# Routed experts of a mixture of experts: weights loaded once per expert into a ring of four places, padding rows left out of the gather

## The chip, the cores and the metric

One program on one core of a Trainium2 chip. The metric is device time in microseconds (us), 2496.18 us for the kernel before, the median of three runs (2492.4 to 2507.52). The engines named below are PE (TensorE, matrix products), DVE (VectorE), ACT (ScalarE), POOL (GpSimd) and SP (SyncE, which here only issues DMA). DMA transfers issued by SP run on queue q1, the indirect ones issued by POOL on q0; both queues are served by the same 16 DMA engines.

## What is computed

One layer of a decoder on 1024 tokens of 1024 channels in float32: a token mixer of four branches, a layer norm, and a mixture of experts with a second layer norm. The change lies in the last. The reference, cut to that part:

```
scores = sigmoid(xt @ router_w.T)                 # 64 experts, groups limited, top 6 of them per token
...
n_asg = n_tok * TOP_K                             # 1024 * 6
e_flat = eidx.reshape(-1)
order = jnp.argsort(e_flat)
...
counts = jnp.bincount(e_flat, length=N_EXPERTS)
padded = (counts + MOE_BLK - 1) // MOE_BLK * MOE_BLK          # MOE_BLK = 128
...
def expert_block(args):
    tok, e = args
    h = xpad[tok]
    return (jax.nn.silu(h @ wg[e]) * (h @ wu[e])) @ wd[e]
...
routed = jax.ops.segment_sum(y_rows * row_gate[:, None], row_tok, num_segments=n_tok + 1)[:n_tok]
shared = (jax.nn.silu(xt @ sh_wg) * (xt @ sh_wu)) @ sh_wd
return (routed + shared).reshape(b, s, d)
```

Each expert has a gate and an up matrix of 1024 x 256 and a down matrix of 256 x 1024, 1 MiB each. With the inputs drawn for this case every expert gets at least 22 rows; 53 experts get up to 128 rows (one block) and 11 get more (two blocks), 75 blocks in all for 6144 assigned rows.

## The kernel before

The program runs four stages after each other: the mixers, their merge, the output projection with the router (`project`), and `experts`. The last one begins with the shared expert over eight tiles of 128 tokens (PE, ACT and POOL), while DVE works out the routing: for each expert the number of blocks, and a table (`table`) in on-chip memory with, for each block, its expert and the rank of its first row. Engines read this table into registers (`expert_of`, line 1434).

Then comes the loop over blocks, two blocks per trip, whose number is read from the table. Each engine runs its own copy of the loop, with semaphores between them. For block b:

- DVE compares ranks and builds a one-hot matrix for block b + 4 (`one_hots`, line 1840), after two reads of the table.
- PE multiplies it with `info` (find, line 1601), which gives each row's token and gate; DVE makes indices of that (`rows`, 1854 to 1858).
- POOL gathers the 128 rows of x from device memory (line 1483). A row of padding gets the index 1024 + its row number, a row of zeros.
- PE turns the gathered block (line 1578), ACT copies it out (1676).
- PE multiplies by gate and up weights (up, line 1588), ACT takes the silu (1683), DVE multiplies by up and gate (`hide`, 1871); PE turns the result (1645), ACT copies it (1719), PE multiplies by the down weights (down, line 1660).
- ACT and DVE copy half of the output each (1727, 1887), and POOL adds the 128 rows to `acc` in device memory with an indirect scatter (line 1522). Padding rows go to spare rows of `acc`.

In one body PE does: transposes of the hidden block b, find for b + 3, up for b + 1, turn for b + 2, down for b. The next scatter, the index copy `idx_out` (line 1874) and with it everything that DVE does behind it wait for the landing of the scatter two blocks back.

Weights lie in two places each: `w_gu` (the area `work[1]`) for gate and up, `w_d` for down. Block b uses place b mod 2. SP loads them for every block anew: gate and up of block b + 1 as soon as up of block b - 1 is done (`load_up`, line 1445), down of block b as soon as down of block b - 2 is done (`load_down`, line 1452). PE waits for its own place's semaphore (`w_gu_in`, `w_d_in`). The order on SP is written out: load_up, load_down in turns.

```
            with sp.Fori(0, n) as i:
                for s in range(2):
                    load_up(2 * i + s + 1, 1 - s)
                    load_down(2 * i + s, s)
```

After the loop SP loads the second layer norm's weights and, when the last scatter has landed, the rows of `acc` (line 1468); the norm and the stores follow.

## Time and profile before

| | us |
|---|---|
| median of 3 runs | 2496.18 |
| lowest, highest | 2492.4, 2507.52 |
| the profiled execution | 2503.28 |
| its span in the trace | 2501.2 |

From the page of the profile, busy time and its share of the span, then the slices (each of 62.5 us, a digit is a tenth of the slice) and the first entries of the chain that ended last:

```profile
PE 2313.7 (93%) x9137; PEld 1439.8 (58%) x9138; DVE 970.4 (39%) x2280; ACT 522.6 (21%) x1085; POOL 502.0 (20%) x346
...
PE   7999999999999999689998999999999999999991
...
PEclk8999999999999999899998999999999999999995
DMA  5123112115211100376311489999999999999985
...
DMA 15%; issue 15%; PE 7%; DVE 3%; DVEq 2%; POOLq 0%; POOL 0%; ACT 0%; ACTq 0%
```

### The profile page before, as it was taken

The numbers are of one execution on the slowest core, as the hardware profiler recorded it, in microseconds if no ns is written. First come the engines' busy times: TensorE is split into PE (matmuls) and PEld (weight loads), VectorE is DVE, ScalarE is ACT, GpSimd is POOL, SyncE is SP.
The fourth block names the chain that finished last, engine by engine and source line by source line (L and its number), as shares of the span: only waits on it lengthen the run. The fifth ranks groups of instructions, "written<-read, shape, count | busy, mean of one in ns | idle before, by whom it ended". The sixth has DMA issues, their size and how long they took to land. (4 is left out here: it accounts for less than half of the span.)

```text
span 2501.2 us, 28818 instructions
## 1 busy us (share of the span) xinstructions
PE 2313.7 (93%) x9137; PEld 1439.8 (58%) x9138; DVE 970.4 (39%) x2280; ACT 522.6 (21%) x1085; POOL 502.0 (20%) x346
## 2 busy tenths in 40 slices
PE   7999999999999999689998999999999999999991
PEld 6887777677766666477454444444444444444440
DVE  2884524430555555386336122222222222222225
ACT  2112213331223333210112211111111111111112
POOL 2442222222221100011002312112122122121113
PEclk8999999999999999899998999999999999999995
DMA  5123112115211100376311489999999999999985
GB/s 165 44 84 97 39 51 64 53 43 137 80 60 49 32 15 17 115 231 224 116 51 50 179 292 323 318 306 317 301 312 322 291 312 329 307 317 314 309 279 167
DMA packets 167837, 444.55 MB, mean 178 GB/s; under 512 B 18992, under 2 KB 88913, under 8 KB 138448
## 3 DMA queue, kind: packets, MB, share of 16 engines
q1 hardware_dynamic: 131792, 330.53, 37.1%
q0 software_dynamic: 26752, 96.21, 15.6%
q10 hardware_dynamic: 9216, 16.78, 1.8%
q8 instruction: 49, 0.80, 0.1%
q14 instruction: 28, 0.23, 0.0%
HBM read 367.45 MB, written 75.50 MB: 177 GB/s over the span
## 5 line engine op out<-in xcount | busy, mean ns | idle before, releaser
L1588 PE MATMUL e_bank<-work 128*128 128x512 f32 x1216 | 566.5, 621 | 6.4 <-issue 1.8
L1588 PEld LDWEIGHTS e_bank<-work 128*128 128x128 f32 x1216 | 234.4, 198 | 282.1 <-issue 277.0
L522 PE MATMUL a_bank<-x_hi,w_hi 128*128 128x512 f32 x928 | 379.1, 409 | 9.2 <-DVE x_lo L882 9.2
L522 PE MATMUL a_bank<-x_hi,w_lo 128*128 128x512 f32 x928 | 366.2, 395 | 0.0
L522 PE MATMUL a_bank<-x_lo,w_hi 128*128 128x512 f32 x928 | 365.9, 394 | 0.0
L1522 POOL DMA_INDIRECT acc<-work,idx_out x76 | 119.7, 1575 | 794.2 <-issue 486.4
L1660 PE MATMUL e_bank<-w_d,hid_t 128*128 128x512 f32 x608 | 274.9, 595 | 1.8 <-DVE work L1887 1.8
L1871 DVE SCALAR_TENSOR_TENSOR hidden<-e_bank,row_gate,silu 128x256 f32<-128x256 f32 x76 | 36.8, 484 | 527.9 <-ACT silu L1683 527.9
L522 PEld LDWEIGHTS a_bank<-x_hi,w_hi 128*128 128x128 f32 x928 | 177.8, 192 | 50.5 <-issue 13.7
L522 PEld LDWEIGHTS a_bank<-x_hi,w_lo 128*128 128x128 f32 x928 | 176.8, 191 | 39.4
L522 PEld LDWEIGHTS a_bank<-x_lo,w_hi 128*128 128x128 f32 x928 | 177.6, 191 | 34.6 <-issue 0.5
L469 POOL CAST w_hi<-w_raw 128x1024 fp32r<-128x1024 f32 x56 | 65.4, 1168 | 552.4 <-PE a_bank L522 552.4
L1660 PEld LDWEIGHTS e_bank<-w_d,hid_t 128*128 128x128 f32 x608 | 110.4, 192 | 112.3 <-issue 112.3
L1683 ACT ACTIVATE silu<-e_bank 128x256 f32<-128x256 f32 x76 | 29.1, 383 | 614.7 <-PE e_bank L1588 614.7
L471 POOL TENSOR_TENSOR w_lo<-w_raw,w_hi 128x1024 fp32r<-128x1024 f32 x56 | 145.1, 2592 | 4.6
L1840 DVE TENSOR_TENSOR one_hot<-e_const,pos 128x1024 bf16 x78 | 95.6, 1225 | 106.4 <-issue 106.4
L1264 PE MATMUL e_bank<-work 128*128 128x512 f32 x256 | 113.1, 600 | 2.1 <-PEq L1087 2.1
L1578 PEld LDWEIGHTS e_bank<-e_const,work 128*128 128x128 f32 x608 | 78.9, 190 | 42.3 <-issue 35.1
L1601 PE MATMUL e_bank<-info,one_hot 128*128 x616 | 67.1, 174 | 38.0 <-DVE one_hot L1840 36.4
L1005 DVE SCALAR_TENSOR_TENSOR reg_s<-a_const,a_bank 128x512 f32<-128x512 f32 (+3 forms) x80 | 34.9, 453 | 164.1 <-PE a_bank L693 164.1
L902 DVE SCALAR_TENSOR_TENSOR reg_b<-reg_b,conv_p 128x1024 f32<-128x1024 f32 x60 | 98.1, 1711 | 0.0
L821 ACT ACTIVATE reg_s<-a_bank 128x512 f32<-128x512 f32 (+3 forms) x128 | 55.9, 437 | 195.7 <-PE a_bank L529 194.8
(314 smaller groups left out, 2697.8 us busy)
## 6 DMA issues: line engine op xcount, KB each, us to landing
work<-in_moe_wg SPq DMA_DIRECT2D x76, 1024.0 KB
work<-in_moe_wu SPq DMA_DIRECT2D x76, 1024.0 KB
w_d<-in_moe_wd SPq DMA_DIRECT2D x76, 1024.0 KB, 7.8
w_raw<-in_w_in SPq DMA_DIRECT2D x54, 512.0 KB, 3.8
gates<-gate_out ACTq DMA_DIRECT2D x64, 256.0 KB, 2.0
g_sb<-gates SPq DMA_DIRECT2D x16, 1024.0 KB, 5.5
work<-in_w_out SPq DMA_DIRECT2D x4, 1024.0 KB, 8.1
late<-in_x SPq DMA_DIRECT2D x8, 512.0 KB, 3.6
```

What stands on the lines that cost most here:

```text
L469: pool.tensor_copy(w_hi[:, c % 2, :, :], w_raw[:, c % 2, :, :]).then_inc(w_hi_ready, 1)
L471: pool.tensor_tensor(w_lo[:, c % 2, :, :], w_raw[:, c % 2, :, :], w_hi[:, c % 2, :, :].bitcast(F32), ALU.subtract).then_inc(w_lo_ready, 1)
L522: ins = pe.matmul(bank[h][:, :], w[:, c % 2, k, :], x[:, k, cols], start=(k == 0 and j == 0), stop=(k == KD - 1 and j == 2))
L821: act.activation(out, src, ACT.Copy).then_inc(fill_out, 1)
L902: ins = dve.scalar_tensor_tensor(conv_y[:, c, :], conv_h[:, c, k:k + S], conv_p[:, c, k:k + 1], conv_y[:, c, :], ALU.mult, ALU.add)
L1264: ins = pe.matmul(bank[2 * (t % 2) + h][:, :], merged[:, k, t * P:(t + 1) * P], w_out[:, k, h * HALF:(h + 1) * HALF], start=k == 0, stop=k ...
L1522: pool.indirect_dma_start(out=acc[:, :], out_offset=bass.IndirectOffsetOnAxis(ap=idx_out[:, s:s + 1], axis=0), in_=y_out[:, s, :], in_offs ...
L1578: ins = pe.transpose(bank[4 + k // 4][:, (k % 4) * P:(k % 4 + 1) * P], x_g[:, s, :].rearrange('p (c k) -> p k c', k=KD)[:, k, :], ident)
L1588: ins = pe.matmul(bank[s][:, :].rearrange('p (m f) -> p m f', m=2), x_gt[:, s, k, :], w_gu[:, s, :, k, :], start=k == 0, stop=k == KD - 1)
L1601: ins = pe.matmul(bank[7][:, 8 * s:8 * s + 6], one_hot[:, s, t, :], info[:, t, bass.ds(e, 1), :].rearrange('p a b -> p (a b)'), start=t == ...
L1660: ins = pe.matmul(bank[2 + h][:, :], hid_t[:, j, :], w_d[:, s, j, h * HALF:(h + 1) * HALF], start=j == 0, stop=j == 1)
L1840: dve.tensor_tensor(one_hot[:, s, :, :], bcast(ranks, 1, NT), pos[:, :, bass.ds(e, 1)].broadcast_to([P, NT, P]), ALU.is_equal).then_inc(oh ...
```

## The change

- `w_gu` and `w_d` become rings of four places. They are laid over `work[1]` and the area of `x1` behind it (`rings_at`), whose contents are dead by then: places 0 and 1 of `w_gu` over `work[1]`, 2 and 3 over the natural-order copy of x1, `w_d` over its transposed copy.
- SP goes through the 64 experts instead of the blocks. A new small table `ends` holds for each expert the number of blocks up to its last. In `step(k)` SP waits until up of expert k - 1's last block is done (`gu_blocks`, counted by PE) and loads gate and up for expert k + 3; waits for the landing of k + 1 and passes that on as one count (`gu_landed`); waits for down of expert k - 2 and loads down for k + 2; passes on the landing of k's down weights (`d_landed`).
- PE reads the block's expert once more ahead of up and ahead of down, waits for the count of landed experts, and addresses place `e & 3` by register. `gu_done` and `down_done` are renamed `gu_blocks` and `d_blocks`.
- The first loads no longer wait for the table: gate and up of experts 0 and 1 at once; the first down weights when the shared expert no longer reads the transposed x1; experts 2 and 3 after four and eight shared tiles.
- The gather gets `bounds_check=S - 1, oob_is_err=False`, so rows with an index of 1024 or more are left out. The scatter is unchanged.
- An expert without rows gets one block all the same (`steps` begins with -1); with these inputs there is none.
- The mixers' semaphores are cleared and freed ahead of `experts`, with a barrier over all engines.

```diff
             def load_up(e, s):
...
-                sp.wait_ge(gu_done, blk + 1)
...
+            def up_landed(s, turn):
+                sp.wait_ge(w_gu_in[s], 32 * turn + 32)
+                sp.sem_inc(gu_landed, 1)
...
+            def blocks_until(e):
+                return sp.value_load(ends[0:1, bass.ds(e, 1)], min_val=0, max_val=MAXB)
+
+            def step(k, s, turn):
+                if not isinstance(k, int) or k + 3 < E:
+                    sp.wait_ge(gu_blocks, blocks_until(k - 1) + 2)
+                    load_up(k + 3, (s + 3) % 4)
+                if not isinstance(k, int) or k + 1 < E:
+                    up_landed((s + 1) % 4, turn + (s + 1) // 4)
+                if not isinstance(k, int) or 2 <= k < E - 2:
+                    sp.wait_ge(d_blocks, blocks_until(k - 2) + 2)
+                    load_down(k + 2, (s + 2) % 4)
+                down_landed(s, turn)
             load_up(0, 0)
-            with sp.Fori(0, n) as i:
-                for s in range(2):
-                    load_up(2 * i + s + 1, 1 - s)
-                    load_down(2 * i + s, s)
...
+            load_up(1, 1)
+            sp.wait_ge(s_gu_done, NT)
+            load_down(0, 0)
+            load_down(1, 1)
+            sp.wait_ge(s_y, NT // 2)
+            load_up(2, 2)
+            load_down(2, 2)
+            up_landed(0, 0)
+            up_landed(1, 0)
+            sp.wait_ge(s_y, NT)
+            load_up(3, 3)
+            load_down(3, 3)
+            down_landed(0, 0)
...
                                         in_offset=bass.IndirectOffsetOnAxis(ap=idx[:, s:s + 1], axis=0)
-                                        ).then_inc(gathered[s], 16)
+                                        bounds_check=S - 1, oob_is_err=False).then_inc(gathered[s], 16)
...
-            def up(blk, s, count):
-                pe.wait_ge(w_gu_in[s], count)
+            def up(blk, s):
+                e = expert_of(pe, blk)
+                pe.wait_ge(gu_landed, e + 1)
                 pe.wait_ge(xgt_ready, blk + 1)
                 pe.wait_ge(h_ready, blk + 1)
                 for k in range(KD):
...
-                                    w_gu[:, s, :, k, :], start=k == 0, stop=k == KD - 1)
-                ins.then_inc(gu_done, 1)
+                                    w_gu[:, bass.ds(e & 3, 1), :, k, :].rearrange('p a m f -> p (a m) f'),
+                                    start=k == 0, stop=k == KD - 1)
+                ins.then_inc(gu_blocks, 1)
+            def down(b, s):
+                e = expert_of(pe, b)
+                pe.wait_ge(d_landed, e + 1)
...
             X(dve.tensor_tensor_scan(le[:, :], end_blk[:, :], n_blk[:, :], 0.0, ALU.mult, ALU.add))
+            dve.tensor_copy(ends[:, :], le[0:1, :])
...
+        nc.clear_and_free_semaphores(used)
+        nc.all_engine_barrier()
```

```order
L1601 ISA
L1601 MATMUL e_bank<-info,one_hot 128x6
L1584 ISA
L1585 REGISTER_ALU
L1588 MATMUL e_bank<-work 128x512 x8
```

The same place after the change:

```order
L1653 ISA
L1653 MATMUL e_bank<-info,one_hot 128x6
L1436 ISA
L1436 TENSOR_LOAD table
L1436 ISA x2
L1621 REGISTER_ALU
L1622 REGISTER_ALU
L1625 REGISTER_ALU
L1625 ISA
L1625 MATMUL e_bank<-w_gu,work 128x512
L1625 ISA
L1625 MATMUL e_bank<-w_gu,work 128x512
```

A read of the table, three register steps and an address step now stand between find and the first matmul of up, and each further matmul of up has an address step of its own. Down has the same ahead of it.

On SP, in the loop, the loads for one block before the change:

```order
L1443 REGISTER_ALU
L1445 ISA
L1445 DMA work<-in_moe_wg 128x2048
L1445 DMA work<-in_moe_wu 128x2048
L1434 ISA
L1434 TENSOR_LOAD table
L1434 ISA x2
L1452 ISA
L1452 DMA w_d<-in_moe_wd 128x2048
```

And the loads of one step over an expert after it (line 1454 passes on a landing, `ends` is the new table):

```order
L1468 REGISTER_ALU
L1443 ISA
L1443 DMA w_gu<-in_moe_wg 128x2048
L1443 DMA w_gu<-in_moe_wu 128x2048
L1454 ISA
L1462 ISA
L1462 TENSOR_LOAD ends
L1462 ISA x2
L1473 REGISTER_ALU
L1449 ISA
L1449 DMA w_d<-in_moe_wd 128x2048
L1458 ISA
```

The three loads still come in the same order, but once per expert, and what the down load waits for lies two experts back.

## Rows read from the trace of the kernel before

**Rows 1.** Windows of the loop and two of its periods: engines' busy time, clock, DMA
```profile
core 0: us, PE busy (x) PEld busy (x) DVE busy (x) ACT busy (x) POOL busy (x), PEclk, DMA share, GB/s
1452.00:2431.00 979.00, 936.45 (x3068) 475.19 (x3067) 240.98 (x730) 170.82 (x365) 186.79 (x146) 0.97 0.95 311
1920.40:1932.26 11.86, 11.84 (x44) 6.03 (x42) 2.08 (x9) 2.34 (x5) 2.56 (x2) 1.00 1.02 321
1932.26:1948.13 15.87, 14.12 (x44) 7.11 (x42) 4.49 (x11) 2.34 (x5) 2.56 (x2) 0.89 0.84 288
```

**Rows 2.** DMA of the loop: share of 16 engines by queue; issues and landing
```profile
q1 hardware_dynamic: 31266, 227.64, 61.8%
q0 software_dynamic: 21025, 76.56, 33.2%
...
work<-in_moe_wg SPq DMA_DIRECT2D x72, 1024.0 KB
...
acc<-work,idx_out POOLq DMA_INDIRECT x73, 8.5
```

**Rows 3.** Waits in the loop, of PE and DVE: us in total, times, longest
```profile
PE e_bank L1601 <- DVE one_hot L1840: 36.4, 43, 2.1
...
DVE idx_out L1874 <- DMA acc<-work,idx_out: 69.4, 53, 2.7
```

**Rows 4.** Chain of waits, 1900 to 1960 us: start, us, what
```profile
1922.24 9.06 DMA acc<-work,idx_out
1931.33 0.07 DVE idx_out L1874
...
1932.94 1.23 DVE one_hot L1840
...
1949.97 8.43 DMA acc<-work,idx_out
```

**Rows 5.** Timeline: start, us, engine, line, operation, idle before it
```profile
1664.14 8.80 PE L1588 MATMUL e_bank<-work 128*128 128x512 f32 x16
...
1918.41 1.23 DVE L1840 TENSOR_TENSOR one_hot<-e_const,pos 128x1024 bf16 x1 [1.17 <-issue]
...
1920.40 0.39 PE L1645 MATMUL e_bank<-e_const,hidden 128*128 128x128 f32 x2
...
1920.63 0.34 PE L1601 MATMUL e_bank<-info,one_hot 128*128 x8
...
1920.99 7.11 PE L1588 MATMUL e_bank<-work 128*128 128x512 f32 x16
...
1932.26 0.39 PE L1645 MATMUL e_bank<-e_const,hidden 128*128 128x128 f32 x2
...
1934.31 1.06 PE L1601 MATMUL e_bank<-info,one_hot 128*128 x8 [1.67 <-DVE one_hot L1840]
...
2418.47 8.80 PE L1588 MATMUL e_bank<-work 128*128 128x512 f32 x16
```

**Rows 6.** Timeline: the first and the last of 75 marks, 74 periods apart
```profile
1452.27 0.39 PE L1645 MATMUL e_bank<-e_const,hidden 128*128 128x128 f32 x2
...
2431.42 0.39 PE L1645 MATMUL e_bank<-e_const,hidden 128*128 128x128 f32 x2
```

**Rows 7.** Line 1434 on PE's sequencer: ns min/median/max, first and last
```profile
L1434 PEldq FUSED_REGOPS  x151: 37/151/156, 1387.6 to 2413.4; - x151
...
L1434 PEldq TENSOR_LOAD <-table x77: 297/303/318, 1387.2 to 2413.0; - x77
```

**Rows 8.** A scatter alone, 2452 to 2458 us (DMA), and the last three in the chain
```profile
q0 software_dynamic: 144, 0.52, 55.4%
...
2433.26 9.84 DMA acc<-work,idx_out
...
2445.05 6.08 DMA acc<-work,idx_out
...
2451.90 5.90 DMA acc<-work,idx_out
```

More of the change, by code:

```diff
@@ L97, in constants_moe @@
     out['even'] = (r % 2 == 0) & (r > 0)
-    out['steps'] = np.tile(P * np.arange(8)[None, :], (P, 1))
+    out['steps'] = np.tile(np.where(np.arange(8) > 0, P * np.arange(8), -1)[None, :], (P, 1))
     out['lower'] = np.tile((np.arange(8)[None, :] < np.arange(8)[:, None]).reshape(1, -1), (P, 1))
@@ L1356, in _, with experts @@
                 dve.tensor_tensor(row, row, b1, ALU.add).then_inc(x1_done, 1)
-def experts(nc, d, c_at, early, work, w_gu, x1d, acc, x1_n, x1_t, scores, scratch, out, sem):
+def experts(nc, d, c_at, early, work, rings_at, x1d, acc, x1_n, x1_t, scores, scratch, out, sem):
     with ExitStack() as ctx:
@@ L1437, in _, with load_up @@
         def _(sp):
[L1438 to L1443 removed]
+            def load_up(e, s):
                 for m, name in enumerate(('moe_wg', 'moe_wu')):
@@ L1454, in load_down, with down_landed @@
                              ).then_inc(w_d_in[s], 16)
-            load_up(0, 0)
-            with sp.Fori(0, n) as i:
-                for s in range(2):
-                    load_up(2 * i + s + 1, 1 - s)
-                    load_down(2 * i + s, s)
-            load_up(2 * n + 1, 1)
-            for s in range(2):
-                load_down(2 * n + s, s)
+            def up_landed(s, turn):
+                sp.wait_ge(w_gu_in[s], 32 * turn + 32)
+                sp.sem_inc(gu_landed, 1)
+            def down_landed(s, turn):
+                sp.wait_ge(w_d_in[s], 16 * turn + 16)
+                sp.sem_inc(d_landed, 1)
+            def blocks_until(e):
[10 more added lines that the diff above has]
+                down_landed(s, turn)
+            load_up(0, 0)
+            load_up(1, 1)
[11 more added lines that the diff above has]
+            down_landed(0, 0)
+            n = trips(sp)
+            step(1, 1, 0)
+            step(2, 2, 0)
+            step(3, 3, 0)
+            with sp.Fori(1, E // 4 - 1) as i:
+                for s in range(4):
+                    step(4 * i + s, s, i)
+            for k in range(E - 4, E):
+                step(k, k % 4, k // 4)
             sp.dma_start(g2, d['ln2_g'].broadcast_to([P, D])).then_inc(ln_in2, 16)
@@ L1650, in body @@
                 if ahead1:
-                    up(b + 1, 1 - s, 32 * i + 32 * (s + 1))
+                    up(b + 1, 1 - s)
                 if ahead:
                     turn(b + 2, s, 16 * i + 32)
-                pe.wait_ge(w_d_in[s], 16 * i + 16)
-                pe.wait_ge(ht_ready, b + 2)
-                pe.wait_ge(y_act, b + 1)
-                pe.wait_ge(y_dve, b + 1)
-                for h in range(2):
-                    for j in range(2):
-                        ins = pe.matmul(bank[2 + h][:, :], hid_t[:, j, :], w_d[:, s, j, h * HALF:(h + 1) * HALF],
-                                        start=j == 0, stop=j == 1)
-                ins.then_inc(down_done, 1)
+                down(b, s)
             turn(1, 1, 16)
@@ L1954, in program @@
         project(nc, d, merged, w_out, half_merged, wo_in, consts_moe, early, x1d, x1_n, x1_t, scores, sem)
-        experts(nc, d, e_at, early, work[0], work[1], x1d, acc, x1_n, x1_t, scores, x1, out, sem)
+        nc.clear_and_free_semaphores(used)
+        nc.all_engine_barrier()
+        experts(nc, d, e_at, early, work[0], rings_at, x1d, acc, x1_n, x1_t, scores, x1, out, sem)
 def kernel(**inputs):
```

60 lines of the change are left out of this document (37 added, 23 removed).

## Prediction

> **What bounds the kernel now.** I read the page by slices first. The last sixteen slices, where the routed experts run, show PE and DMA both at 9 tenths, so neither can be named from the page. The transposes that open a block (L1645) are a clean mark: the first after the opening stands at 1452.27 us, the last but one block's at 2431.42 us, 74 periods apart [rows 6]. That is 979.15 us, 13.23 us per block of 128 rows; everything the change touches is in it or beside its two ends. In this stretch PE is busy 936 of 979 us at a mean clock of 0.97, and the DMA share is 0.95 [rows 1].
>
> Next the waits. PE never waits for weights there; its named wait is for the one-hot matrix of DVE, 36.4 us in 43 places, and DVE in turn waits 69.4 us for the landing of the scatter into acc [rows 3]. The chain of waits gives the mechanism: scatter from 1922.24 for 9.06 us, the index copy at 1931.33, two table reads, the one-hot from 1932.94 for 1.23 us, and about 28 us after the first scatter another one that again takes 8.43 us [rows 4]. So the loop is bound by a ring through DVE, POOL and DMA, and PE only just fits inside it.
>
> The timeline shows PE's own need. A period in which the one-hot came early runs from 1920.40 to 1932.26, 11.86 us [rows 5]; in windows it has clock 1.00 and PE busy 11.84 of 11.86 us [rows 1]. The next one lasts 15.87 us: find (L1601) waits until 1934.31, is issued at the sequencer's pace (1.06 us against 0.34 us when it lay ready) and clock falls to 0.89 [rows 1, 5]. A fallen clock makes up (L1588) take 8.80 us in place of 7.11 us [rows 5]. There are 22 such ups in the 74 periods, the first at 1664.14 and the last at 2418.47 us [rows 5]: 22 x 1.7 = 37 us.
>
> **A formula for the period.** Call L the time from the issue of a scatter to its landing; its median is 8.5 us [rows 2]. The scatter is issued 1.84 us after the transposes (1920.40 to 1922.24), and from landing to the first matmul of find it is 2.98 us (1931.33 to 1934.31) [rows 4, 5]. With period P, find starts at x = 1.84 + L + 2.98 - P after the next transposes. From the first matmul of up to the next transposes it is 11.27 us (1920.99 to 1932.26), and from the start of a find that came last to up it is 1.15 us (1.06 plus a gap of 0.09) [rows 5]. So P = 11.27 + 1.15 + x, or P = 8.62 + L/2, never under 11.86. At L = 8.5 that is 12.87; with 37/74 = 0.5 us for the clock it is 13.37, against 13.23 measured. I take it as good to 0.15 us.
>
> **Part 1, weights once per expert.** The inputs route 6144 assignments so that 53 experts need one block and 11 need two: 75 blocks, run as 76. Before, each block loads 3 MiB: 76 of each kind in the page, 72 in the loop, which take 61.8% of 979 us = 605 us of all 16 DMA engines, 8.3 us per block [rows 2]. After there are 64 loads; four are issued before the loop and none in its last three blocks, so about 60 of the 74 periods have one and 14 have none.
>
> **Part 2, padding rows.** Gather and scatter together take 33.2% of 979 us = 325 us, 4.45 us per block [rows 2]. A scatter by itself takes 55.4% of 6 us = 3.3 us [rows 8]. The gather is thus about 1.15 us. Real rows are 6144 of 76 x 128 = 63%, so 0.42 us per block is saved. The scatter keeps all rows. DMA work of a period with a load goes from 12.75 to 12.33 us, of one without to 4.0 us.
>
> Neither part is on PE's path by itself; both are worth only what they take from L. The bounds: a scatter with no other traffic landed after 6.08 and 5.90 us [rows 8], so L lies between 5.9 and today's 8.5. For the 14 periods without a load I take under 7.0. For the 60 with one the contention is nearly what it was (12.33 against 12.75 us of work), but the queue behind it is shorter after each two-block expert; I give it a quarter of the 2.6 us of excess, L = 7.9. This is the weakest number of the sum.
>
> **Part 3, what PE pays.** Now up and down each begin by reading the expert number. The read costs 0.30 + 0.15 + 0.15 = 0.60 us in the sequencer, and five or six register steps at about 0.05 us (the smallest of the same rows is 37 ns) make it 0.87 us [rows 7]. For down it is hidden: it is issued while up and the turn run, 8 us. For up it stands behind find, whose wait holds the sequencer. From the start of find to its last issue is 1.06 - 0.18 = 0.9 us, so up starts 0.9 + 0.87 = 1.8 us after it in place of 1.15. Two results. First, P = 11.27 + 1.8 + x, or P = 8.94 + L/2. Second, the floor rises: even when no scatter is late the one-hot ends at 1918.41 + 1.23 = 1919.64, 0.76 us before the transposes [rows 5]; find can be issued 0.14 us later, up 1.8 us after that, at 1921.6 and not at 1920.99. The floor is 11.86 + 0.6 = 12.46 us, reached once L is under 7.0.
>
> Does the sequencer run ahead of the waiting find? The find that came last took 1.06 us and the one that lay ready 0.34 [rows 5], so it does not. The Trainium skill, TensorE: Matmul & The Clock Gate, section on the array's architectural detail, gives TensorE a queue of 64 instructions; read as a run-ahead past the wait, it would hide the read. Without the read the sum below falls by 60 x 0.32 + 14 x 0.6 = 28 us. I go by the row and keep the other as a rival.
>
> **Part 4, the rest.** The register address that each matmul of up and down now needs is one step of about 0.05 us beside 0.43 us of array time: nothing. SP gains reads and waits, but each load is issued three experts ahead. All three pieces of an expert go out together after up, where the down piece was sent apart before; it lies under PE's work unless the scatter meets it. Opening: the loads for experts 2, 3 and 4 fall on the first gathers; one load more ahead of a gather would be 8.3 us, none 0, and I take +4 us. The end: the last blocks have no load beside them, and the scatter that took 9.84 us in the chain [rows 8] falls to about 6, -4.5 us with what follows. Semaphore clearing and one more barrier: from the end of the one-hot to the find that waits for it is 0.14 us (1932.94 + 1.23 to 1934.31, rounded) [rows 4, 5], and ten such steps give +1.5 us; the bounds are 0 and three times that. The copy of the block ends: 0.15 us. Net +1.
>
> **Sum.** Periods with a load: 8.94 + 3.95 = 12.89, plus 0.15 for the clock (fewer finds come late, about 5 periods at 1.7 us over 60) = 13.04; 60 x 13.04 = 782. Without: 14 x 12.46 = 174. Together 957 against 979, -22; with part 4, -21. The profiled execution took 2503.28 us (span 2501.2 and 2.1 around it), so 2482; the median of the runs is 0.28% lower, 2496.18, so I forecast **2474 us**.
>
> **Rivals.**
> - *Scatters get out of the way* (0.21). If the 15% fewer weight bytes let the queue drain, L falls under 7.0 everywhere and all 74 periods stand on the floor: 74 x 12.46 = 922, -57, about 2440. For it: DMA work averages (60 x 8.3)/74 + 4.0 = 10.8 us a block, well under 12.46. Against: 53 experts have one block, in long runs.
> - *The read costs nothing* (0.05). If find and the read behind it are issued while find waits, the floor stays 11.86 and the sum is 28 us less: 2446. For it only that an early find does lie ready in a queue [rows 5].
> - *Scatters stay as slow* (0.22). The three pieces issued together meet the scatter. At L = 8.5, P = 13.19 plus 0.25 for the clock: 60 x 13.44 + 174 = 980, about 2497. If weights always share the engines half and half, the 3.3 us of scatter work doubles, L is 9.2, P is 13.54 and the time some 2515. By the Trainium skill, DMA: Bandwidth & Descriptors, section on queues, rings and completion order, each engine turns between its queues packet by packet, which is this sharing.
> - *The read trips the clock* (0.11), the slower side. Up now stands behind a gap of 0.9 us of reading in every block, and in the long period shown an idle of 1.67 us was enough for the clock to fall [rows 1, 5]. If every second period falls, as in the alternating stretch, 37 x 1.7 = 63 us comes in place of the 9 I charged: 2474 + 54 = 2528. It decides if the gap alone is enough with the one-hot early. Against it: 43 finds waited [rows 3] and 22 ups were slow.
> - *Padding is not left out of the traffic* (0.03): 0.42 us more DMA work, L some 0.2 us longer, 2480.
>
> **Chances and range.** My own forecast, 2460 to 2487, gets 0.38. About 1% is what a measurement of this kernel can tell, so the faster line is at 2471: half of my forecast and the first two rivals give 0.19 + 0.21 + 0.05 = 0.45 faster; the other half, 0.20 of the slow scatters and the padding case give 0.19 + 0.20 + 0.03 = 0.42 within 1%; the clock rival and the tail of the slow scatters 0.13 slower. The range 2432 to 2515 takes in the floor (2440) and the sharing case and leaves out the clock rival.
>
> **What would show it.** In the profile after: 64 loads of each kind; the scatter's median landing near 7.9 us (7 or less: scatters out of the way; 8.5 or more: as slow); PE idle of 0.6 to 0.9 us by issue ahead of the first up matmul in nearly every block; short periods of 12.4 and none of 11.9; fewer ups of 8.8 us. My forecast is wrong if up still follows find at once, if the short periods stay at 11.86, or if PE waits for w_gu.

## The result, and the profile after

The changed kernel takes 2517.92 us (median of 20 runs, 2504.98 to 2526.88), the kernel before beside it 2505.51 us (20 runs, 2491.51 to 2513.78). The ratio is 1.0062, with an interval of 1.0046 to 1.0077: slower by 0.6%. I had forecast 2474 us against 2496, a ratio of 0.991. That is within 1% of before, on the other side from my forecast, and just above the range, which ended at 2515. The kernel before took 9.3 us more in these 20 runs than in the three that I forecast from; on 2496.18 us the ratio gives 2511.7.

The page of the changed kernel, its parts 1, 2, 4 and 6, beside the same lines of before:

```profile
PE 2282.0 (91%) x9137; PEld 1424.1 (57%) x9138; DVE 966.5 (38%) x2281; ACT 522.6 (21%) x1085; POOL 506.6 (20%) x346
...
PE   7999999999989999699998889899999999999991
...
DMA  5122111115221100476112558899787888877754
...
PE 29%; issue 6%; DMA 5%; DVE 2%; DVEq 1%; POOLq 0%; POOL 0%; ACT 0%; SPq 0%; ACTq 0%
...
w_gu<-in_moe_wg SPq DMA_DIRECT2D x64, 1024.0 KB
```

The weight loads are down to 64 of each kind, and the DMA digits of the loop are mostly 7 and 8 where they were 9. In the chain DMA fell from 15% to 5% and "issue" from 15% to 6%, while PE rose from 7% to 29%: the chain now runs through PE's own instructions. Seen from the page alone, this is a kernel relieved of its transfers. It is slower all the same.

The marks, first and last of the same 73 periods (the transposes that open block 1 and block 74), are found in the timeline of the changed kernel, and the windows view gives the stretch between them:

```profile
1431.07 0.40 PE L1697 MATMUL e_bank<-e_const,hidden 128*128 128x128 f32 x2
...
1459.73 0.39 PE L1697 MATMUL e_bank<-e_const,hidden 128*128 128x128 f32 x2
...
2445.28 0.39 PE L1697 MATMUL e_bank<-e_const,hidden 128*128 128x128 f32 x2
```

```profile
1459.00:2445.00 986.00, 907.26 (x3069) 460.85 (x3068) 239.81 (x730) 170.93 (x365) 191.37 (x146) 0.98 0.80 251
```

The loop takes 985.55 us against 979.15 [rows 6]. PE is busy 29 us less than in the same stretch of before, at a clock of 0.98 for 0.97, and the DMA share is 0.80 for 0.95 [rows 1]. So some 78 us in which PE does nothing stand in the loop, where it was 43.

The spans of the two profiled executions differ by 12.1 us (2513.3 and 2501.2). By stretches: the first period, from the first transposes to the first mark, takes 28.66 us against 17.86 (+10.8); the loop +6.4; what follows the last mark 68.0 against 69.8 us (-1.8); and the first transposes come 3.3 us earlier.

That last number hides a cost of the change. The router's last sigmoid (L1328), ahead of all that the change touches, starts at 1320.3 us and not at 1327.2; over the fourteen profiles of this study it starts anywhere from 1320.3 to 1330.6 us. From there to the first transposes, over the shared expert, the changed kernel takes 110.8 us against 107.2 (+3.5). All nine profiles with the ring of four places have 110.2 to 111.0 us there, the five without it 107.2 to 107.5. POOL's waits in this stretch show why, the changed kernel first and the kernel before second:

```profile
POOL hidden L1529 <- DMA x1d<-work: 10.7, 1, 10.7
```

```profile
POOL hidden L1493 <- DMA x1d<-work: 3.3, 1, 3.3
```

POOL waits for the store of the zero rows behind x1. In the changed kernel 4 MiB of gate and up weights leave at 1322.2 to 1323.5 us, ahead of it, and the store lands after 11.2 us and not after 3.8. So the parts that the change touches cost 19 us in this profile, and 7 us of them are masked by an earlier start.

The waits of PE and DVE in the loop, total us, times and longest, and the DMA issues with their landing:

```profile
PE e_bank L1625 <- issue: 71.5, 71, 1.1
PE e_bank L1653 <- DVE one_hot L1885: 6.3, 11, 1.0
```

```profile
DVE idx_out L1919 <- DMA acc<-work,idx_out: 22.0, 30, 1.6
```

```profile
q1 hardware_dynamic: 25632, 185.61, 51.0%
q0 software_dynamic: 21024, 62.28, 29.3%
...
acc<-work,idx_out POOLq DMA_INDIRECT x73, 8.1
```

Both waits of the ring have shrunk as they should: PE's for the one-hot from 36.4 to 6.3 us, DVE's for the scatter from 69.4 to 22.0 us [rows 3]. In their place stands one row that before did not show: ahead of up (L1625) PE waits by "issue" in 71 of 73 blocks, 1.0 us each.

The timeline shows it in place: start, us, engine, line, operation, and in brackets the idle time before it. The stretch is two periods of the changed kernel, the second one late:

```profile
1751.19 1.23 DVE L1885 TENSOR_TENSOR one_hot<-e_const,pos 128x1024 bf16 x1 [1.17 <-issue]
...
1753.18 0.39 PE L1697 MATMUL e_bank<-e_const,hidden 128*128 128x128 f32 x2
...
1753.41 0.34 PE L1653 MATMUL e_bank<-info,one_hot 128*128 x8
...
1754.62 7.13 PE L1625 MATMUL e_bank<-w_gu,work 128*128 x16 [0.86 <-issue]
...
1765.90 0.39 PE L1697 MATMUL e_bank<-e_const,hidden 128*128 128x128 f32 x2
...
1766.28 1.07 PE L1653 MATMUL e_bank<-info,one_hot 128*128 x8
...
1768.43 8.82 PE L1625 MATMUL e_bank<-w_gu,work 128*128 x16 [1.08 <-issue]
```

In the first period the one-hot ends at 1752.42, 0.76 us before the transposes. Find (L1653) follows them at once, in 0.34 us, and up begins 0.86 us after find has ended. In the period of before with the one-hot just as early, up followed find at once and the next transposes came after 11.86 us [rows 5]; here they come after 12.72 us. In the second period find starts at 1766.28, and up stands 2.15 us behind that.

What PE's sequencer does in that gap stands in the instructions by line, with ns min/median/max, then first and last start. First the read (L1436), then what up issues itself (L1625):

```profile
L1436 PEldq FUSED_REGOPS  x2: 42/96/151, 1753.5 to 1753.9; - x2
L1436 PEldq TENSOR_LOAD <-table x1: 312/312/312, 1753.6 to 1753.6; - x1
L1436 PEldq SEQ_ASSERT  x1: 18/18/18, 1754.1 to 1754.1; - x1
```

```profile
L1625 PEldq FUSED_REGOPS  x4: 46/46/46, 1754.5 to 1754.9; - x4
...
L1625 PEldq ALU_OP  x1: 36/36/36, 1754.4 to 1754.4; - x1
```

The read begins at 1753.5, when the last step of find has been issued, and the first weight load of up starts at 1754.61: 1.1 us.

### The profile page after: what moved, and what is told of

Same layout as the page of the kernel before. It is cut to its first block and busy times, and to the rows that moved or that the text cites. A ratio compares the mean times of both kernels' runs of the same rounds, so it can differ in the third digit from the quotient of the medians.

```text
span 2513.3 us, 30432 instructions
## 1 busy us (share of the span) xinstructions
PE 2282.0 (91%) x9137; PEld 1424.1 (57%) x9138; DVE 966.5 (38%) x2281; ACT 522.6 (21%) x1085; POOL 506.6 (20%) x346
## 5 line engine op out<-in xcount | busy, mean ns | idle before, releaser
L1625 PE MATMUL e_bank<-w_gu,work 128*128 x1216 | 561.8, 616 | 74.4 <-issue 72.6
L1625 PEld LDWEIGHTS e_bank<-w_gu,work 128*128 128x128 f32 x1216 | 231.9, 196 | 348.1 <-issue 348.1
L1639 PE MATMUL e_bank<-w_d,hid_t 128*128 x608 | 275.3, 596 | 1.1 <-ACT hid_t L1763 1.1
L1264 PE MATMUL e_bank<-work 128*128 128x512 f32 x256 | 111.4, 593 | 2.1 <-PEq L1087 2.1
L1614 PEld LDWEIGHTS e_bank<-e_const,work 128*128 128x128 f32 x608 | 79.5, 190 | 49.7 <-issue 35.1
L1720 ACT ACTIVATE work<-e_bank 128x512 f32<-128x512 f32 x152 | 82.5, 594 | 50.8 <-PE e_bank L1614 50.8
```

Of the source, the lines that this page charges most:

```text
L1264: ins = pe.matmul(bank[2 * (t % 2) + h][:, :], merged[:, k, t * P:(t + 1) * P], w_out[:, k, h * HALF:(h + 1) * HALF], start=k == 0, stop=k ...
L1614: ins = pe.transpose(bank[4 + k // 4][:, (k % 4) * P:(k % 4 + 1) * P], x_g[:, s, :].rearrange('p (c k) -> p k c', k=KD)[:, k, :], ident)
L1625: ins = pe.matmul(bank[s][:, :].rearrange('p (m f) -> p m f', m=2), x_gt[:, s, k, :], w_gu[:, bass.ds(e & 3, 1), :, k, :].rearrange('p a m ...
L1639: ins = pe.matmul(bank[2 + h][:, :], hid_t[:, j, :], w_d[:, bass.ds(e & 3, 1), j, h * HALF:(h + 1) * HALF].rearrange('p a f -> p (a f)'), ...
L1720: ins = act.activation(x_gt[:, s, 4 * h:4 * h + 4, :], bank[4 + h][:, :].rearrange('p (k c) -> p k c', k=4), ACT.Copy)
```

## The experiments

The table has what the runs gave, for the loop of 73 periods, the first period ahead of it, the median and the shortest period, and the median idle time of PE between find and up. "Late finds" are those that came over 0.3 us after the transposes, "slow ups" those of about 8.8 us in place of 7.1. The ratio of after_pad rests on three runs. Loops, periods and counts come from one profiled execution of each kernel.

| kernel | ratio to before, interval | loop us | first period | median / shortest | late finds | slow ups | gap before up |
|---|---|---|---|---|---|---|---|
| before | 1 | 979.2 | 17.86 | 13.20 / 11.69 | 50 | 16 | 0.05 |
| after | 1.0062, 1.0046 to 1.0077 | 985.6 | 28.66 | 12.93 / 11.70 | 17 | 10 | 1.01 |
| read_early | 1.0011, 0.9991 to 1.0031 | 955.6 | 28.58 | 12.79 / 11.69 | 31 | 9 | 0.25 |
| before_reads | 1.0127, 1.0088 to 1.0166 | 993.9 | 16.58 | 13.58 / 11.71 | 38 | 4 | 0.83 |
| pad_only | 0.9990, 0.9970 to 1.0011 | 964.2 | 18.21 | 13.13 / 11.71 | 49 | 9 | 0.10 |
| after_pad | 1.0167, 1.0117 to 1.0218 | 993.2 | 28.57 | 13.12 / 11.69 | 19 | 10 | 1.00 |
| early_opening | 0.9971, 0.9952 to 0.9990 | 966.7 | 16.05 | 12.50 / 11.71 | 32 | 13 | 0.25 |
| both_early | 0.9733, 0.9699 to 0.9766 | 912.7 | 16.25 | 12.08 / 11.70 | 19 | 5 | 0.23 |
| before_dve | 0.9697, 0.9669 to 0.9725 | 900.2 | 17.97 | 12.15 / 11.69 | 19 | 2 | 0.04 |
| after_half | 0.9867, 0.9845 to 0.9889 | 933.5 | 25.29 | 12.80 / 11.71 | 0 | 0 | 0.95 |
| early_half | 0.9671, 0.9643 to 0.9699 | 882.0 | 24.92 | 12.06 / 11.69 | 1 | 0 | 0.21 |
| after_dve | 0.9882, 0.9849 to 0.9916 | 933.9 | 28.86 | 12.49 / 11.69 | 11 | 6 | 0.65 |
| dve_pad | 0.9710, 0.9683 to 0.9738 | 907.8 | 18.33 | 12.40 / 11.69 | 21 | 1 | 0.05 |
| down_with_up | 0.9957, 0.9931 to 0.9983 | 957.9 | 16.16 | 12.24 / 11.71 | 26 | 12 | 0.24 |

### The read of the expert number

**read_early** is the changed kernel with the read for up issued at the start of the body, ahead of the transposes, so that it stands before find's wait and not behind it.

```diff
+                e_up = expert_of(pe, b + 1) if ahead1 else None
                 pe.wait_ge(h_ready, b + 3)
...
-                    up(b + 1, 1 - s)
+                    up(b + 1, 1 - s, e_up)
```

> The changed kernel with up's read of the expert number moved to the start of the body, ahead of the transposes; nothing else differs. Theory A (the read behind find is what ate the gain; the trace of after shows PE idle 0.87 to 1.12 us by issue ahead of nearly every up): the idle is gone, short periods are 11.8 to 11.9 us in place of 12.8, and the time falls by about 74 x 0.6 = 45 us against after, to about 0.985 to 0.99 of before. Theory B (the ring of scatters through DVE and POOL bounds the loop whatever PE does): the idle is gone but finds wait longer for the one-hot in its place, periods average 13.2 and the time falls by 10 us at most. Theory C (the slower opening, 28.7 us in place of 17.9, and the barrier are the loss): no change of the loop, still 1.005 of before.

Measured: 1.0011 in place of 1.0062, far short of the 0.985 to 0.99 of Theory A. In the profiled executions the loop fell by 30.0 us, to 955.6, and the gap before up from 1.01 to 0.25 us. The waits of PE in the loop of read_early (from 1470 to 2340 us):

```profile
PE e_bank L1653 <- DVE one_hot L1886: 19.8, 24, 2.4
PE e_bank L1625 <- issue: 17.3, 63, 0.4
```

The idle time by "issue" is down to 0.3 us a block, but the wait for the one-hot has come back: with less ahead of up, more finds arrive before their one-hot (31 late ones for 17). Removing 0.73 us of gap per block in the mean (53 us in 73 blocks) therefore gives 30 us of loop, and 0.5% of the time. The median run fell less than the loop of the single profile, about 13 us; each kernel has one profile alone, and the ten runs of read_early spread over 12 us, so the 30 us are known no better than that. The short periods are 12.0 to 12.1 us now and not 11.8 to 11.9: something beside the read is left (early_half, below).

**before_reads** is the opposite edit: the kernel before, with the same two reads added whose values nothing uses.

```diff
+                expert_of(pe, blk)
                 pe.wait_ge(w_gu_in[s], count)
...
+                expert_of(pe, b)
                 pe.wait_ge(w_d_in[s], 16 * i + 16)
```

> The kernel before with one read of the table more ahead of up and ahead of down in the loop, whose result is not used; weights and gathers as before. Theory A: up starts 0.9 to 1.1 us behind find in every period, the floor rises from 11.86 to 12.8, and the 20-odd early finds of before pay it fully and the late ones in part: +25 to +45 us, 1.010 to 1.018 of before. Theory B: scatters set the period, PE's extra microsecond is taken from the wait for the one-hot: under +10 us.

Measured: 1.0127, the loop 14.7 us longer, a gap of 0.83 us before up. The reads alone make the kernel before slower by 1.3%, 32 us; the profiled execution, 2514.87 us, was the fastest of its five runs (median 2528.20), so its loop shows less. The short periods rise from 11.8 to 11.9 us to 12.6 to 12.7. The gap is a little smaller than that of the changed kernel, which has the address steps too.

**after_half** and **early_half** load half of every weight matrix from expert 4 on, once in the changed kernel and once in read_early. This makes the scatters land in time, and leaves PE's own floor to be seen.

```diff
+                part = KD * FE if isinstance(e, int) and e < 4 else KD * FE // 2
                 for m, name in enumerate(('moe_wg', 'moe_wu')):
-                    sp.dma_start(w_gu[:, s, m, :, :].rearrange('p k f -> p (k f)'),
+                    sp.dma_start(w_gu[:, s, m, :, :].rearrange('p k f -> p (k f)')[:, 0:part],
```

> The changed kernel with half of every weight matrix loaded from expert 4 on (the other half of each place keeps older values, so from there on the experts' products are not the reference's). DMA work of a loaded period falls by 4 us. It separates the two halves of after's loss: scatters land within 7 us, no find waits, and all periods stand on the floor that the read sets. If that floor is 12.8: 74 x 12.8 = 947 us of loop, 38 us under after, about 0.990 of before. If the floor is what I predicted, 12.46: 922 us and 0.981. If PE's read were nothing: 11.9 and 0.963.

> read_early with half of every weight matrix from expert 4 on (other half keeps older values, products not the reference's). With scatters in time and no read behind find all periods should be equal, at the floor of the ring of places without the read: 12.0 to 12.1 us (register steps and waits ahead of up still cost 0.2), loop about 880 us, 53 less than after_half's 933. It measures the read by itself: 0.7 us per period if that holds; if after_half's floor of 12.8 has another cause, early_half shows 12.8 too.

Measured: in after_half 72 of 73 periods lie between 12.72 and 12.98 us, with a median of 12.80; no find is late, and DVE never waits for a scatter, whose median landing is 6.2 us. In early_half the median is 12.06 us, and 70 of 73 periods are under 12.6. The difference of the loops is 51.4 us, 0.7 us per period, and this is the read. Against the 11.86 us of before 0.2 us stay with the read out of the way: up's gap is 0.21 us there and not 0.05. What up still issues in it are the arithmetic and address steps of its place in the ring. One period of each, from the timelines, after_half first:

```profile
1498.65 0.39 PE L1699 MATMUL e_bank<-e_const,hidden 128*128 128x128 f32 x2
...
1500.21 7.13 PE L1627 MATMUL e_bank<-w_gu,work 128*128 x16 [0.98 <-issue]
...
1509.53 1.23 DVE L1887 TENSOR_TENSOR one_hot<-e_const,pos 128x1024 bf16 x1 [1.20 <-issue]
...
1511.49 0.39 PE L1699 MATMUL e_bank<-e_const,hidden 128*128 128x128 f32 x2
```

```profile
1524.84 0.39 PE L1700 MATMUL e_bank<-e_const,hidden 128*128 128x128 f32 x2
...
1525.61 7.13 PE L1627 MATMUL e_bank<-w_gu,work 128*128 x16 [0.21 <-issue]
...
1536.90 0.39 PE L1700 MATMUL e_bank<-e_const,hidden 128*128 128x128 f32 x2
```

Every scatter is in time here, and half the weight traffic is gone, and yet the changed kernel's period stays at 12.8 us. This is the floor that the prediction had put at 12.46.

### The one-hot's place in the ring

**before_dve** leaves the change out altogether. The two table reads of DVE (1.2 us between the index copy and the one-hot in the chain of before, 1931.33 to 1932.94 with the copy [rows 4]) are moved ahead of `hide`, where DVE waits for ACT anyway.

```diff
+                got = reads(b + 4) if ahead else None
                 if ahead1:
...
-                    one_hots(b + 4, s)
+                    one_hots(b + 4, s, got)
```

> The kernel before with DVE's two reads moved in the same way, weights per block and padding as before. Ring theory: P = L/2 + 8.0 in place of 8.6, waiting finds go from 43 to under 20 and low ups from 22 to a few, -35 to -60 us, 0.976 to 0.986 of before. If the DMA engines, at a share of 0.95, are the real bound: landing later by what the ring gave, -12 us or less (12.75 us of DMA work per block stand against 13.23).

Measured: 0.9697, 2423.33 us, the fastest kernel of this study. Its waits of PE and DVE in the loop, and the queues:

```profile
PE e_bank L1601 <- DVE one_hot L1843: 6.5, 12, 1.2
```

```profile
DVE idx_out L1877 <- DMA acc<-work,idx_out: 94.5, 70, 3.3
```

```profile
q1 hardware_dynamic: 31248, 227.55, 65.8%
q0 software_dynamic: 21021, 76.56, 33.4%
...
acc<-work,idx_out POOLq DMA_INDIRECT x73, 8.2
```

The bytes are those of before, the scatter lands after 8.2 us (8.5 before), and DVE waits for it even longer, 94.5 us. But each period in which the one-hot was late used to pay those 1.2 us of reads as well. Now 36 of the 73 periods are under 12 us, where 19 were, and only 2 ups run at the slow clock. The DMA engines, 0.95 busy before, moved the same bytes in a loop 79 us shorter, at 0.99: their load had not been the limit. The ring through the scatter was, and its cheapest part to remove was on DVE. The windows view gives the loop of before_dve (us, busy time of PE, PEld, DVE, ACT and POOL, clock, DMA share, GB/s):

```profile
1450.50:2350.70 900.20, 889.93 (x3068) 455.32 (x3067) 242.50 (x730) 170.83 (x365) 186.71 (x146) 1.00 0.99 338
```

At its shortest period, 11.70 us, the loop would take 854 us, so 46 us still lie above PE's own pace here.

**after_dve** makes the same edit in the changed kernel, **both_early** makes it in early_opening (below), where up's read is early as well, and **dve_pad** adds the left-out padding rows to before_dve.

> The changed kernel with only DVE's two reads moved; up's own read stays behind find. If the read costs time only because find can't be issued before the one-hot is there (one-hot 0.76 us ahead of the transposes, read behind it), a one-hot 1.2 us earlier hides the read: in blocks whose scatter is in time up follows find without a gap, short periods are 11.7 to 11.9 us with the read in place, and the loop falls from 986 to under 930 us, about 0.98 of before (the slow opening stays). If the read blocks PE by itself wherever it stands: no period under 12.7 and a loop over 945 us.

> early_opening with DVE's two reads of the table moved ahead of its wait for silu, so that they no longer stand between the landing of a scatter and the one-hot. If the ring landing, reads, one-hot, find, scatter still sets the late periods: 1.2 us less in the ring; landing to find 1.8 us in place of 3.0, nearly all finds in time, periods of 11.8 to 12.1 us in most blocks, the loop 40 to 60 us under read_early's 956 us, 0.975 to 0.985 of before. If DMA throughput is what remains: landings grow later and under 15 us are gained.

> before_dve (0.970 of before) with the padding rows left out of the gather as well: weights per block, two places, DVE's reads ahead of its wait. If the padding is worth what pad_only's loop showed (964 against 979 us), some 5 to 15 us come off before_dve: 0.964 to 0.968 of before, the fastest so far. If it only moved waits about: 0.970.

Measured: 0.9882, 0.9733 and 0.9710. The timeline of after_dve shows what becomes of the read of up when the one-hot comes earlier:

```profile
1475.78 1.23 DVE L1888 TENSOR_TENSOR one_hot<-e_const,pos 128x1024 bf16 x1
...
1479.02 0.39 PE L1697 MATMUL e_bank<-e_const,hidden 128*128 128x128 f32 x2
...
1479.45 7.11 PE L1625 MATMUL e_bank<-w_gu,work 128*128 x16
...
1490.72 0.39 PE L1697 MATMUL e_bank<-e_const,hidden 128*128 128x128 f32 x2
```

The one-hot ends 2.0 us before the transposes and not 0.8. The sequencer gets through find and the read before PE has finished the block, up begins with the last of find still running, and the period is 11.70 us with the read in it. 26 blocks of after_dve look like this, and 33 have the gap of over 0.8 us. So the read is not dear in itself: it costs what of its 1.1 us is left when the wait ahead of it ends late. And the ring of four places brings nothing even with both reads out of the way: both_early, at 0.9733, is not faster than before_dve, at 0.9697. Its first loads still cost 3.3 us beside the shared expert, and its third period is 17.42 us for 11.70 (the section on the opening has the cause). after_dve, which keeps the read and the slow opening, stands 1.7% behind dve_pad.

### The padding rows

**pad_only** is the kernel before with the bounds on the gather, and **after_pad** the changed kernel without them.

```diff
-                                        in_offset=bass.IndirectOffsetOnAxis(ap=idx[:, s:s + 1], axis=0)
-                                        ).then_inc(gathered[s], 16)
+                                        in_offset=bass.IndirectOffsetOnAxis(ap=idx[:, s:s + 1], axis=0),
+                                        bounds_check=S - 1, oob_is_err=False).then_inc(gathered[s], 16)
```

> The kernel before with the bounds on the gather alone (padding rows left out), weights for every block. If less DMA work makes scatters land sooner: q0's share falls from 33 to about 30%, the median landing from 8.5 to about 8.2 us, the loop gets 5 to 15 us shorter (0.994 to 0.998). If the weights' traffic alone matters: no change within 5 us. If skipping rows costs POOL time: slower, gathers issued later.

> The changed kernel with the bounds on the gather undone, so all 128 rows are gathered. If the padding rows are worth 0.4 us of DMA work per block: landing of scatters 0.2 to 0.3 us later than in after, time 1.007 to 1.012 of before (after: 1.006). If they are worth nothing: the same as after.

Measured: 0.9990 for pad_only, within its interval no change, and the same again in dve_pad against before_dve (0.9710 and 0.9697). The profiled execution of pad_only has a loop 15 us shorter, but it was the fastest of ten (2482.24 us, median 2492.21). In the changed kernel the bounds may be worth something: without them 1.0167 (three runs) in place of 1.0062, some 1%, although the two loops profiled differ by 7.6 us only. With so few runs of after_pad the size stays open; I take half a per cent to one. The bytes are left out as said: q0 moves 62.28 MB in the loop of the changed kernel and 76.56 in that of before_dve, which gathers all rows.

### The opening

**early_opening** is read_early with one more wait on SP: the loads for expert 3 start when the first two gathers have landed.

```diff
             sp.wait_ge(s_y, NT)
+            sp.wait_ge(gathered[0], 32)
             load_up(3, 3)
```

> read_early with one wait more on SP: the loads for expert 3 (and behind them those for 4 and on) go out only when the gather for block 2 has landed. Theory A plus C (the opening costs its own 10.8 us: the first period is 28.6 us in after and in read_early, 17.9 before, because the gather for block 2 lies behind 5 MiB of weights): the first period falls to 18 to 20 us, 8 to 10 us less than read_early, 0.996 to 0.998 of before. If the opening is late for another reason (stores of the shared expert): no change.

Measured: the first period falls from 28.58 to 16.05 us, and the time from 1.0011 to 0.9971 (on another chip), which is 10 us. Not all of the 12.5 us is kept. The loads that were held back now leave just ahead of the first scatter of the loop, which lands after 10.74 us, and in the next period find waits for its one-hot:

```profile
1469.98 1.10 PE L1654 MATMUL e_bank<-info,one_hot 128*128 x8 [3.72 <-DVE one_hot L1887]
```

That period takes 18.73 us where read_early has 12.54, and over the first five periods 7.1 us of the gain are left (70.6 against 77.7 us). This is also the larger part of why the loop in the table is 11 us longer than that of read_early. What stood there in the changed kernel, from its timeline:

```profile
1430.05 0.33 SPq L1443 DMA_DIRECT2D w_gu<-in_moe_wg  x1
...
1432.92 0.33 SPq L1443 DMA_DIRECT2D w_gu<-in_moe_wg  x1
...
1442.60 0.33 SPq L1443 DMA_DIRECT2D w_gu<-in_moe_wg  x1
...
1444.11 1.06 POOL L1519 DMA_INDIRECT work<-x1d,idx  x1 [10.77 <-issue]
...
1452.82 1.97 PE L1614 MATMUL e_bank<-e_const,work 128*128 128x128 f32 x8 [10.26 <-DMA work<-x1d,idx]
```

Three sets of gate and up weights leave within 13 us, the last 1.5 us ahead of the gather, and the turn (L1614) waits 10.26 us for a gather that in the kernel before let it wait 2.92 us. PE's clock in this stretch is 0.76.

### The down load beside the scatter

**down_with_up** is early_opening with the down weights sent right behind the gate and up weights, one expert ahead.

```diff
+                if not isinstance(k, int) or 3 <= k < E - 1:
+                    sp.wait_ge(d_blocks, blocks_until(k - 3) + 2)
+                    load_down(k + 1, (s + 1) % 4)
...
-                if not isinstance(k, int) or 2 <= k < E - 2:
-                    sp.wait_ge(d_blocks, blocks_until(k - 2) + 2)
-                    load_down(k + 2, (s + 2) % 4)
```

> early_opening with SP's down load issued together with the two up loads (for expert k + 1, place long free) and not after down of expert k - 2, which the trace of after shows at 0.2 us past the transposes, right ahead of the scatter. If that piece is what makes scatters late: landing falls from 8.1 towards 7 us, late finds from 32 to under 20, the loop 15 to 25 us shorter than early_opening's 967. If the total of the traffic matters and not its place: the same within 5 us.

Measured: median landing of the scatter 7.7 us for 8.1, late finds 26 for 32, loop 957.9 for 966.7 us, but 0.9957 for 0.9971 with intervals that overlap. The direction is that of the theory, the size can't be told from nothing.

The landing of each scatter by itself tells more than the median. In the changed kernel the one issued at 1767.74 lands after 5.9 us, the one issued at 1850.93 after 9.2 us. The first one has no load issued ahead of it in its period, since the expert before it had two blocks; the second has gate, up and down weights issued in the 5.9 us ahead of it, the down load last, by 1.8 us. Of the 73 scatters of the loop 22 land within 6.4 us, beside and behind the two-block experts; the others take 6.6 to 9.8 us, as before. In the kernel before one of 73 landed within 6.5. The issue times sort them further. With no weight load issued in the 7 us ahead, 13 scatters took 5.9 to 6.2 us. With all three, the 11 whose down load left 3.9 to 4.6 us ahead took 6.2 to 7.0 us, the 47 whose down load left 1.5 to 2.7 us ahead 7.3 to 9.8. (The last two had a down load alone, and took 5.9 and 6.2 us.) So the place of the down load does count in the changed kernel. In down_with_up, where 45 scatters have all three loads 4 us or more ahead, they took 6.4 to 9.9 us, 7.7 in the median: the place is not all of it.

## Why the prediction was wrong, step by step

**What bounds the loop** held, and more strongly than I used it. I named the ring of scatter, index copy, two table reads, one-hot and find. The two table reads stood in it with 1.2 us, and taking those out shortens the loop by 79 us, nearly four times the 21 us that I expected of the whole change.

**Part 1 and 2, the traffic: right in mean.** I had 60 periods at 7.9 us and 14 under 7, about 7.7 in the mean; the scatters of the loop took 7.7 us (before 8.4). I had thought of the 60 as lowered a little each. In fact the landing is either near 6 us or what it was. The mean hid that: by my formula L under about 7.4 is worth nothing, because the floor takes it. With each scatter's own L in it, the formula with floor gives 945 us for the loop and not the 935 of the mean: +10 us.

**Part 3, the period and its floor with the read: the first step that failed.** The mechanism was right: the read for down is hidden, the one for up stands behind find's wait, and the sequencer does not run past that wait. I had 1.8 us from the start of a late find to up, measured are 2.15; the short periods 12.46, measured 12.80. In both the term is 0.34 us too small. I had taken the load, two steps of 0.15 us and five or six small ones; there are in addition an assertion, arithmetic of 36 ns a piece and an address step of 46 ns, and what lies between them. The runs split it. The read raises the floor by 0.74 us, where I had 0.60: from 11.86 to some 12.6 in before_reads, from 12.06 (early_half) to 12.80 (after_half). The other 0.20 us, 12.06 against 11.86, stay without the read: Part 4 had put the register addresses of the ring at "nothing". It matters far more than 0.34 us looks: with it the formula gives 962 us, +17 us.

The queue of 64 instructions that the Trainium skill gives TensorE (TensorE: Matmul & The Clock Gate, section on the array's architectural detail), read as a run-ahead past a wait, was the rival with 0.05. The trace does not show it: 71 of 73 blocks have the gap. after_dve shows what there is of it: once the wait has ended, find and the read are got through while PE still works.

**The clock.** I had charged 9 us, about 5 slow ups. There were 10, which at 1.7 us is 17 us: +8. The rival that the read's gap of 1 us trips the clock did not come true: there were fewer slow ups than the 16 of before.

**Counting.** Two numbers in the prediction are miscounted. From block 1 to block 74 there are 73 periods, not 74, so that the mean of before was 13.41 us and not 13.23; and of the ups 16 were slow, not 22. The two slips made my formula look good to 0.15 us. For 73 periods it gives about 965 us with 16 slow ups, against 979: it was 14 us short. For the changed kernel it gives 944 for my 957; with the three corrections above (+10, +17, +8) it is 979, against 985.6 measured. The last 7 us I can't place.

**Part 4.** The opening was the second mis-sized term: +4 us forecast between bounds of 0 and 8.3, measured +10.8; early_opening takes it out of the first period, and of that 7 us are left after five periods. I had priced one load ahead of the gather; there are three sets. The end gave -1.8 us for -4.5: the scatter did fall from 9.84 to 6.0 us, but not all of that lay on the path. After the last sigmoid of the routing DVE and ACT start 1.30 us later and not 0.44, about +0.9 us for the barrier, where I had +1.5. A term that I did not have at all is the store of the zero rows behind the first 4 MiB of weights: with the barrier it makes the shared expert 3.5 us longer.

**A statement that was wrong:** "All three pieces of an expert go out together after up". The order on SP has a wait for down of expert k - 2 between them, and in the timeline the down load leaves 0.2 us behind the transposes, 1.5 us ahead of the scatter (1740.72 and 1742.22), as before. I had taken the down load for out of the scatter's way; with it so close ahead the scatters took 7.3 us or more.

**What made the sign: the gain that did not come.** In my sum the read cost 28 us of loop (957 us with it, 929 without). Taking it out in read_early gave 30 us in the profiles (13 by the medians), so this price held. What failed is the gain beside it. Lighter traffic without the read was to take the loop from 979 to 929 us, 50 us; read_early went from 979.2 to 955.6, 24 us. By the formula some 10 of the missing 26 us are the ring's own address steps and 6 the clock (9 slow ups). The rest is mostly the formula itself: it falls 14 us short of the loop of before too, which my two miscounts had hidden, and the runs don't show what those 14 us are. So 24 us of gain stood against 30 for the read, 11 for the opening and 3.5 beside the shared expert. The read is shown by edits both ways (read_early, before_reads), the opening by an edit of its own; the wait beside the shared expert is read from the traces, and no run held the first loads back.

## What to carry to other kernels

A read of a register value that stands behind a wait is paid on the engine's path when that wait ends last, here 0.74 us a period of its 1.1 (12.80 against 12.06 us); issued ahead of the wait it was hidden, and it belongs at the start of the body, on every engine of the ring. Where a loop is bound by a ring through a transfer, look first for what else stands in that ring: removing 1.2 us of register reads from it gave 3%, leaving out 18% of the bytes beside it (304 to 248 MB in the loop) nothing that could be measured even with PE's read hidden (1.0011), and 0.3% with the opening mended as well (0.9971). And when a prefetch is made deeper, look at which small transfers its first burst meets: here a store of zero rows, a gather and, once the burst was held back, a scatter.

## What the runs showed of the hardware

- A read of one number out of on-chip memory into a register of PE's sequencer: 0.31 us for the load itself, 1.1 us from its first step to the weight load that uses it.
- An indirect scatter of 128 rows of 4 KB landed after 5.9 to 6.2 us where no weight load had been issued in the 7 us ahead of it (13 scatters of the changed kernel), after 6.2 to 7.0 where gate, up and down weights had been, the last 3.9 to 4.6 us ahead (11), and after 7.3 to 9.8 where the last left 1.5 to 2.7 us ahead (47); with every weight load halved (after_half) all took 5.9 to 6.8 us, though as many loads stood around them.
- A plain store of 512 KB (the zero rows, x1d<-work) landed after 3.8 us in the kernel before and after 11.2 us in the changed kernel, where 4 MiB of loads had been issued 3 to 5 us ahead of it.
- All 16 DMA engines at a share of 0.99 (before_dve) did not stop a loop from running 8% faster than at 0.95: a share near 1 did not say that the transfers were the limit.
- PE's clock fell less often in the profile of every other kernel than in that of the kernel before (16 slow ups in its profile; 10 in the changed kernel, 4 in before_reads, 2 in before_dve). A regular gap of 1.0 us ahead of up left it up: after_half has 71 such gaps and no slow up. In the changed kernel all ten slow ups stand behind a find that took 1.02 to 1.08 us in place of 0.34, as at 1766.28: find took 1.07 us, the gap was 1.08, and up took 8.82 us. Of the 46 short finds none had a slow up behind it; 17 of the 27 long ones had none either. In the kernel before it is the same: 16 slow ups behind 52 long finds, none behind 21 short ones.
